# Per-head key norms in a two-layer hybrid decoder: squares transposed by TensorE and summed by VectorE, roots spread by transposes of a broadcast column

**Trace summary.** The page is one execution under the profiler, slowest core; times in us unless marked ns, Lnnn a source line. Parts: engine busy times, 40 slices in busy tenths (PEclk is TensorE's granted clock), DMA queues, the critical chain, the costliest instruction groups (busy, mean ns, idle before and its releaser), DMA issues.

```text
span 703.5 us, 8614 instructions; the slowest of 8 cores (694.6 to 703.5 us)
## 1 busy us (share of the span) xinstructions
PE 622.5 (88%) x3364; PEld 454.9 (65%) x3364; DVE 528.1 (75%) x544; ACT 474.8 (67%) x523; POOL 89.9 (13%) x96
## 2 busy tenths in 40 slices
PE   6969999989999999999998987987977977777686
PEld 6969656667888888856654546655555545555464
DVE  2576889786555555699989989878778777879776
ACT  4546778784666555877677757767656677866674
POOL 2868110002010000010004410000000000100000
PEclk9989999997999999999999999999999999999998
DMA  8586599995011124649999999999999999999992
GB/s 243 164 247 240 208 284 337 334 313 185 14 61 61 61 82 171 247 159 291 322 349 340 337 322 325 345 337 345 332 323 337 347 339 340 327 332 338 342 337 74
DMA packets 29029, 184.50 MB, mean 262 GB/s; under 512 B 3195, under 2 KB 3963, under 8 KB 8637
## 3 DMA queue, kind: packets, MB, share of 16 engines
q1 hardware_dynamic: 28480, 183.51, 78.2%
q10 hardware_dynamic: 509, 0.43, 0.2%
HBM read 183.41 MB, written 0.52 MB: 261 GB/s over the span
## 4 chain that ended last, share of the span: by engine, by line
PE 36%; issue 29%; DMA 14%; DVE 13%; ACT 7%; POOL 1%; POOLq 0%; SPq 0%; ACTq 0%; DVEq 0%
PE banks L500 9%; PE banks L502 9%; PE banks L501 9%; DVE w_lo L1170 9%; DMA w_raw<-in_w_ple 8%; ACT w_hi L882 5%; PE banks L678 3%; DMA w_raw<-in_w_ckv 3%; DMA w_raw<-in_w_bout 2%; PE banks L649 2%; DMA w_raw<-in_w_conv 1%; PE banks L558 1%; PE banks L559 1%; PE banks L666 1%; PE banks L667 1%
## 5 line engine op out<-in xcount | busy, mean ns | idle before, releaser
L1170 DVE TENSOR_TENSOR w_lo<-w_raw,w_hi 128x2048 fp32r<-128x2048 f32 (+2 forms) x171 | 379.7, 2231 | 89.5 <-ACT w_hi L882 88.9
L882 ACT ACTIVATE w_hi<-w_raw 128x2048 fp32r<-128x2048 f32 (+2 forms) x171 | 317.6, 1860 | 121.1 <-DMA w_raw<-in_w_conv 53.2
L558 PE MATMUL banks<-w_hi,u_both 128*128 128x512 f32 x192 | 82.0, 427 | 37.0 <-DVE w_lo L1170 36.4
L559 PE MATMUL banks<-w_lo,u_both 128*128 128x512 f32 x192 | 78.1, 407 | 0.0
L558 PEld LDWEIGHTS banks<-w_hi,u_both 128*128 128x128 f32 x192 | 37.4, 195 | 57.4 <-DVE w_lo L1170 26.7
L500 PE MATMUL banks<-w_hi,u_hi 128*66 128x512 f32 x128 | 51.1, 399 | 3.4 <-DVE w_lo L1170 3.3
L502 PE MATMUL banks<-w_hi,u_lo 128*66 128x512 f32 x128 | 50.4, 393 | 0.0
L501 PE MATMUL banks<-w_lo,u_hi 128*66 128x512 f32 x128 | 50.3, 393 | 0.0
L500 PE MATMUL banks<-w_hi,x_hi 128*128 128x288 f32 x128 | 40.2, 314 | 8.6 <-DVE x_lo L1229 5.4
L559 PEld LDWEIGHTS banks<-w_lo,u_both 128*128 128x128 f32 x192 | 37.7, 196 | 6.8
L501 PE MATMUL banks<-w_lo,x_hi 128*128 128x288 f32 x128 | 39.6, 309 | 0.0
(11 more groups left out here) (267 smaller groups left out, 1300.9 us busy)
## 6 DMA issues: line engine op xcount, KB each, us to landing
w_raw<-in_w_conv SPq DMA_DIRECT2D x64, 1024.0 KB, 10.9
w_raw<-in_w_ple SPq DMA_DIRECT2D x31, 1024.0 KB, 10.8
w_raw<-in_w_gate SPq DMA_DIRECT2D x16, 1024.0 KB, 7.8
w_raw<-in_w_bout SPq DMA_DIRECT2D x16, 1024.0 KB, 10.9
w_raw<-in_w_aout SPq DMA_DIRECT2D x12, 1024.0 KB, 6.3
w_raw<-in_w_kv SPq DMA_DIRECT2D x7, 1024.0 KB, 9.3
w_raw<-in_w_q SPq DMA_DIRECT2D x8, 768.0 KB, 6.9
w_raw<-in_w_ckv SPq DMA_DIRECT2D x8, 576.0 KB, 10.7
```

The source lines that it names most:

```text
L558: pe.matmul(dst, still[0][:, k, :], mh, start=k == 0, stop=False)
L559: mm = pe.matmul(dst, still[0][:, k, :], ml, start=False, stop=k == KT - 1)
L882: act.activation(w_hi[:, s % RING, 0:WIDTH[s]], raw_slot(s), ACT.Copy).then_inc(weights_hi, 1)
L1170: dve.tensor_tensor(w_lo[:, s % RING, 0:WIDTH[s]], raw_slot(s), f32(w_hi[:, s % RING, 0:WIDTH[s]]), ALU.subtract).then_inc(weights_split, 1)
```

**Starting point.**

- time, median of 3: 704.28 us (701.39 to 704.79)
- span of the profiled execution, slowest core: 703.5 us
- spans of the 8 cores: 694.6 to 703.5 us
- TensorE busy: 622.5 us (88%)
- VectorE busy: 528.1 us (75%)
- ScalarE busy: 474.8 us (67%)
- GpSimd busy: 89.9 us (13%)
- attention's pair loop, first key sum to last score: about 165 to 279 us of the span
- DMA share in 340 to 380 us: 1.00, 340 GB/s
- DMA share in 190 to 204 us: 0.24, 76 GB/s

**Task.**

```python
def rmsnorm(x, g):
    x32 = x.astype(jnp.float32)
    y = x32 * lax.rsqrt(jnp.mean(x32 * x32, axis=-1, keepdims=True) + EPS)
    return (y * g.astype(jnp.float32)).astype(x.dtype)
...
    kv = (rmsnorm(c_kv, kv_norm_g) @ w_kv_up).reshape(bsz, s_len, N_HEADS, QK_NOPE + V_HEAD)
    k_nope, v = kv[..., :QK_NOPE], kv[..., QK_NOPE:]
    k_rope_h = jnp.broadcast_to(k_rope[:, :, None, :], (bsz, s_len, N_HEADS, QK_ROPE))
    k = jnp.concatenate([k_nope, k_rope_h], axis=-1)
    q = apply_rope_tail(rmsnorm(q, qn_g), cos, sin)
    k = apply_rope_tail(rmsnorm(k, kn_g), cos, sin)
    o = causal_block_attention(q, k, v).reshape(bsz, s_len, ATT_WIDTH)
```

**Modification.** The squares of each head are turned by four 128x128 transposes into the bank in which this head's scores are made later, and VectorE sums them along the free axis. The products with ones and their bank are gone. VectorE adds the rotary part as before. The root is no longer split: each head's spread is four transposes of a root column broadcast to 66 columns. In a step the squares are turned right after the even head's keys, one step later than the sums were made for the first pair; each head's spread now follows its score instead of preceding it. Waits on semaphores are moved accordingly.

```diff
@@ tensor
-                if h >= 2 and h % 2:
-
-                    pe.wait_ge(var_ready, K_ROOT + h // 2)
...
-            def key_sum(p, m):
-
-                if m == 0:
-                    pe.wait_ge(k_squared, 2 * p + 2)
-
-                    pe.wait_ge(k_split, 2 * p + 2)
-                i, t = divmod(m, TT)
-                mm = pe.matmul(banks[:, SUMS_BANK, m:m + 1], squares[:, i, t * P:(t + 1) * P], ones[:, 0:1],
-                               start=True, stop=True)
-                if m == 2 * TT - 1:
-                    mm.then_inc(sums_done, 1)
-
-            def score(h, p):
-
-
-                between = h % 2 and p < PAIRS
-                i, q = h % 2, slice(0, TOK)
-                pe.wait_ge(r_split, h // 2 + 1)
+            def turn_squares(h):
+
+                i = h % 2
+                pe.wait_ge(k_squared, h + 1)
                 if h >= 2:
 
-                    pe.wait_ge(r_copied, h - 1)
                     pe.wait_ge(scaled, h - 1)
                 for t in range(TT):
-                    dst = banks[q, i, t * P:(t + 1) * P]
-                    pe.matmul(dst, r_hi[:, i * TT + t, :], ident_r[:], start=True, stop=False)
-                    mm = pe.matmul(dst, r_lo[:, i * TT + t, :], ident_r[:], start=False, stop=True)
+                    tok = slice(t * P, (t + 1) * P)
+                    mm = pe.transpose(banks[:, S_BANK + i, tok], squares[:, i, tok], ident[:])
+                mm.then_inc(squares_turned, 1)
+
+            def spread(h):
+
+                i, q = h % 2, slice(0, TOK)
+                pe.wait_ge(root_ready, K_ROOT + h // 2 + 1)
+                if h >= 2:
+
+                    pe.wait_ge(r_copied, h - 1)
+                for t in range(TT):
+                    r = r_k[:, i * TT + t:i * TT + t + 1].to_broadcast([P, TOK])
+                    mm = pe.transpose(banks[q, i, t * P:(t + 1) * P], r, ident[:])
                 mm.then_inc(r_spread, 1)
+
+            def score(h):
+
+                i, q = h % 2, slice(0, TOK)
                 pe.wait_ge(k_split, h + 1)
+                pe.wait_ge(sums_taken, h + 1)
...
-                    if between:
-                        key_sum(p, m)
...
+                if 0 <= p - SCORE_LAG < PAIRS:
+                    turn_squares(2 * (p - SCORE_LAG))
+                    turn_squares(2 * (p - SCORE_LAG) + 1)
                 if 0 <= p - TURN_LAG < PAIRS:
                     turn_probs(2 * (p - TURN_LAG))
...
                 if 0 <= p - SCORE_LAG < PAIRS:
+                    score(2 * (p - SCORE_LAG))
                     if p - 1 in MIX_AT:
 
                         pe.wait_ge(mix_split, (MIX_AT[p - 1] + 1) * LT)
                     if p - 1 in VALUE_AT:
 
                         pe.wait_ge(values_taken, VALUE_AT[p - 1] + 1)
-                    score(2 * (p - SCORE_LAG), p)
-                    score(2 * (p - SCORE_LAG) + 1, p)
-                if p == 0:
-                    for m in range(2 * TT):
-                        key_sum(p, m)
+                    spread(2 * (p - SCORE_LAG))
+                    score(2 * (p - SCORE_LAG) + 1)
+                    spread(2 * (p - SCORE_LAG) + 1)
@@ scalar (round_keys; the split of the root is gone)
-                    act.wait_ge(sums_done, h // 2)
+                    act.wait_ge(squares_turned, h - 1)
...
-                if p < PAIRS:
-                    act.wait_ge(root_ready, K_ROOT + p + 1)
-
-                    act.wait_ge(r_spread, 2 * p)
-                    act.activation(r_hi[:], r_k[:].unsqueeze(2).to_broadcast([P, 2 * TT, TOK]), ACT.Copy).then_inc(
-                        r_hi_done, 1)
@@ vector
+            def sum_keys(p):
+
+                if p:
+                    dve.wait_ge(root_ready, K_ROOT + p)
+                for i in range(2):
+                    dve.wait_ge(squares_turned, 2 * p + i + 1)
+                    dve.tensor_reduce(var_k[:, i, :], banks[:, S_BANK + i, :].rearrange("p (t n) -> p t n", t=TT), AX.X,
+                                      ALU.add).then_inc(sums_taken, 1)
+                dve.wait_ge(sums_taken, 2 * p + 2)
+                dve.scalar_tensor_tensor(var_k[:], var_k[:], 1.0 / QKH, ss_kr[:].unsqueeze(1).to_broadcast([P, 2, TT]),
+                                         ALU.mult, ALU.add).then_inc(var_ready, 1)
...
+                if 0 <= p - SCORE_LAG < PAIRS:
+                    sum_keys(p - SCORE_LAG)
                 if 0 <= p - TURN_LAG < PAIRS:
                     rest_of_probs(2 * (p - TURN_LAG))
...
-                if p < PAIRS:
-                    dve.wait_ge(r_hi_done, p + 1)
-                    dve.tensor_tensor(r_lo[:], r_k[:].unsqueeze(2).to_broadcast([P, 2 * TT, TOK]), f32(r_hi[:]),
-                                      ALU.subtract).then_inc(r_split, 1)
```

More of the change, by code:

```diff
@@ L252, in build @@
              ("kr_tmp", [P, TT, ROPE], F32), ("cq_nat", [P, LORA], F32)],
-            [("gap", 4 * (2 * TT * LORA + 2 * LT * T + 2 * T)), ("r_hi", [P, 2 * TT, TOK], F32R),
-             ("gap", 4 * 3 * HEADS * TOK),
+            [("gap", 4 * (2 * TT * LORA + 2 * LT * T + 2 * T)), ("gap", 4 * (2 * TT + 3 * HEADS) * TOK),
              ("pT_hi", [P, TT, GROUP * TOK], F32R), ("pT_lo", [P, TT, GROUP * TOK], F32R),
              ("scores", [P, 2, T], F32), ("r_wide", [P, 2, T], F32),
-             ("r_lo", [P, 2 * TT, TOK], F32R), ("y_nat", [P, CHUNK], F32),
+             ("gap", 4 * 2 * TT * TOK), ("y_nat", [P, CHUNK], F32),
              ("kT_hi", [P, K_RING, T], F32R), ("kT_lo", [P, K_RING, T], F32R)],
@@ L308, in build @@
         pT_hi, pT_lo, kT_hi, kT_lo = (B[n] for n in ("pT_hi", "pT_lo", "kT_hi", "kT_lo"))
-        scores, r_wide, r_hi, r_lo = (B[n] for n in ("scores", "r_wide", "r_hi", "r_lo"))
+        scores, r_wide = B["scores"], B["r_wide"]
         nat, h1, h1_hi, h1_lo, e_nat, eT = (B[n] for n in ("nat", "h1", "h1_hi", "h1_lo", "e_nat", "eT"))
@@ L317, in build @@
         banks = ctx.enter_context(nc.psum_tensor("banks", [P, 8, 512], F32))
-        K_BANK, SUMS_BANK, S_BANK, U_BANK, IDLE_BANK, E_BANK = 4, 5, 6, 4, 4, 4
+        K_BANK, S_BANK, U_BANK, IDLE_BANK, E_BANK = 4, 6, 4, 4, 4
         STAT_COL = 300
@@ L345, in build @@
         k_done, k_squared, k_hi_done, k_split = sems("k_done", "k_squared", "k_hi_done", "k_split")
-        sums_done, r_hi_done, r_split = sems("sums_done", "r_hi_done", "r_split")
+        squares_turned, sums_taken = sems("squares_turned", "sums_taken")
         r_spread, r_copied = sems("r_spread", "r_copied")
@@ L476, in root @@
                 pool.wait_ge(var_ready, n + 1)
+                if n - K_ROOT in range(1, PAIRS):
+                    pool.wait_ge(r_spread, 2 * (n - K_ROOT))
                 pool.tensor_tensor(dst, src, minus_half[0:rows, 0:src.shape[-1]], ALU.pow).then_inc(root_ready, 1)
@@ L640, in keys @@
                 mm.then_inc(weights_used if h % GROUP == GROUP - 1 else k_done, 1)
-            def key_sum(p, m):
-                if m == 0:
-                    pe.wait_ge(k_squared, 2 * p + 2)
-                    pe.wait_ge(k_split, 2 * p + 2)
-                i, t = divmod(m, TT)
-                mm = pe.matmul(banks[:, SUMS_BANK, m:m + 1], squares[:, i, t * P:(t + 1) * P], ones[:, 0:1],
-                               start=True, stop=True)
-                if m == 2 * TT - 1:
-                    mm.then_inc(sums_done, 1)
-            def score(h, p):
-                between = h % 2 and p < PAIRS
+            def turn_squares(h):
+                i = h % 2
+                pe.wait_ge(k_squared, h + 1)
+                if h >= 2:
+                    pe.wait_ge(scaled, h - 1)
+                for t in range(TT):
[3 more added lines that the diff above has]
+            def spread(h):
                 i, q = h % 2, slice(0, TOK)
-                pe.wait_ge(r_split, h // 2 + 1)
+                pe.wait_ge(root_ready, K_ROOT + h // 2 + 1)
                 if h >= 2:
                     pe.wait_ge(r_copied, h - 1)
-                    pe.wait_ge(scaled, h - 1)
                 for t in range(TT):
-                    dst = banks[q, i, t * P:(t + 1) * P]
-                    pe.matmul(dst, r_hi[:, i * TT + t, :], ident_r[:], start=True, stop=False)
-                    mm = pe.matmul(dst, r_lo[:, i * TT + t, :], ident_r[:], start=False, stop=True)
+                    r = r_k[:, i * TT + t:i * TT + t + 1].to_broadcast([P, TOK])
+                    mm = pe.transpose(banks[q, i, t * P:(t + 1) * P], r, ident[:])
                 mm.then_inc(r_spread, 1)
+            def score(h):
+                i, q = h % 2, slice(0, TOK)
                 pe.wait_ge(k_split, h + 1)
+                pe.wait_ge(sums_taken, h + 1)
                 if h % GROUP == 0:
@@ L678, in score @@
                     mm = pe.matmul(dst, still, moving, start=m == 0, stop=m == len(products) - 1)
-                    if m == len(products) - 1:
-                        mm.then_inc(scores_done, 1)
-                    if between:
-                        key_sum(p, m)
-                if between:
```

(7 more changed lines are left out.)

**Outcome.** Run time went up by 1.1%.

The changed kernel takes 710.28 us (median of 4, 709.63 to 711.0), the kernel before took 702.84 us in the same session (median of 4): the ratio is 1.0109, with a 95% interval of 1.0077 to 1.014. It is slower by 7.4 us. The forecast was 712.5 us. Ratios and their intervals leave out executions in which one die ran at a lower granted clock, so they need not be the quotient of two medians.

A forecast was written before the change was run, and what follows sets the result against it. TensorE was taken as the limit: 16.9 us removed, 20.0 us added, so plain work about 3 us more, plus 5 us of stalls and 1 us of other waits, 9 us slower: 712.5 us, range 706 to 718.

The forecast's parts named there:

- TensorE bounds the stage, and what the stage loses goes into the total: Pair loop: TensorE works without a gap through a step, other engines partly idle; the stage's gain or loss reaches the total.
- Four transposes of 128 columns at 0.87 us: Added on TensorE: the price of four 128-column transposes, 0.87 us, used for turned squares and for spreads.
- Squares 13.9 us, spreads 6.1 us more: Added on TensorE: sixteen heads of turned squares, 13.9 us; each spread 0.38 us longer, sixteen times, 6.1 us; together 20.0 us.
- Key sums taken out of the odd scores, 10.3 us: Removed on TensorE: odd head's score falls from 2.85 to 1.38 us, 1.47 us in seven steps, 10.3 us.
- out of the first step, 4.6 us: Removed on TensorE: the first pair's key sums, standing alone, 3.14 us after 1.49 us of idleness.
- The granted clock given back, 2 us: Behind the first pair's sums: clock at 0.50 for 3.4 us or somewhat more; giving it back is worth about 2 us.
- Stalls of 0.85 us ahead of mix and values in six steps, 5 us: Steps 3 to 8: mix or values wait for ScalarE's copy of the odd spread, about 0.85 us each, 5 us.
- A wait of at most 1 us in the last scoring step: Last scoring step: no keys separate turned squares from the spread needing their root; estimated 1 us or less.
- A short cover in the first scoring step, at most 1 us: First scoring step: short cover between turned squares and the spread needing their root; estimated 1 us or less.
- The forecast's strongest rival: Transposes at today's spread pace, 0.5 us a head: 8 us added against 16.9 removed, with stalls 700.5 us; chance of faster 0.10.

**Why the forecast of the time was right, and which of its steps were wrong.**

The kernel became slower by 1.09% because of new waits of TensorE that the change's order creates, with a low granted clock behind the longest of them, and not because of its transposes. What shows it: the odd head's spread was put ahead of its score, and one split of a weight slot on VectorE behind the last root; with the same transposes, products, copies and sums, the ratio to before went from 1.0109 to 0.9954. The attention stage, from the last turned queries to the last turned outputs in the mean of the eight cores, went from 147.2 to 136.8 us (140.4 before the change). The forecast (slower, 712.5 us, range 706 to 718) held, at 710.28 us, but two errors in its sum went opposite ways: that the time came out so near is in part luck. Its terms added to the 704.28 us of before also give 713.3 us, not the 712.5 us stated.

**TensorE bounds the stage, and what the stage loses goes into the total: right.** The stage grew by 6.8 us and the median time by 7.4 us.

**Four transposes of 128 columns at 0.87 us: wrong by a factor of two.** The forecast took "x8" in the row of the turned latents for four transposes of two instructions each, and the text on the profile ahead of it said so too. It was eight transposes of one instruction: two latent tiles are turned there in a row. The plain products of float32 with the column of ones do take two. The same chain of the kernel before had a turn of four transposes alone, of the rotary part, at half the price:

```profile
116.38 0.44 PE banks L586 x4
```

The changed kernel shows it by counts (duration min/median/max in ns, first and last start):

```profile
L661 PE MATMUL banks<-ident,r_k x64: 269/272/421, 175.5 to 284.6; 128*66 128x128 f32 x64
...
L649 PE MATMUL banks<-ident,squares x64: 270/272/273, 168.7 to 273.6; 128*128 128x128 f32 x64
```

Sixteen heads of four transposes are 64 instructions in each row. A head costs 0.44 us, from the 0.87 us for both heads of a pair in the chain.

**Squares 13.9 us, spreads 6.1 us more: wrong in size, the second also in sign.** The squares take 16 x 0.44 = 7 us. A spread went from 0.49 to about 0.45 us; with it alone put into the kernel before, the kernel took 701.42 us, a ratio of 0.9988 that can't be told from 1. So about 13 us of the 20 us of added work were not there. Added up start to start on one core (core 4), TensorE's time in the stage without its idle gaps fell from 139.2 to 134.9 us, although the forecast had it grow by 3 us.

**Key sums taken out of the odd scores, 10.3 us: right; out of the first step, 4.6 us: in part.** No product with ones is left, and an odd score takes 1.39 us instead of 2.85. Of the 4.6 us, 1.49 us were idle time ahead of the first sums on the slowest core, and that wait was moved rather than removed: now the first score waits for VectorE's first sum, 0.9 us in the mean of the eight cores, where the first sums waited 0.8 us before.

**The granted clock given back, 2 us: it was given back and lost again.** Behind the first keys the windows now read 1.00 instead of 0.50, though on two of the eight cores the clock still fell later in the first scoring step. But in the last scoring step, on all eight, TensorE idled for 4.0 us and the clock then read 0.50, the 1.2 GHz level: six products of a score took 2.80 and 2.43 us instead of 1.39, and a spread 0.85 instead of 0.45, together 2.9 us on the slowest core. The forecast did not see a second place for it.

**Stalls of 0.85 us ahead of mix and values in six steps, 5 us: right.** The odd head's spread stands directly ahead of the mix or the values, which wait for ScalarE's copy of it. Measured were six waits of 0.68 to 0.89 us, 4.6 us in all. With the odd head's spread put ahead of its score, they went and the stage became 5.7 us shorter (ratio 1.0027).

**A wait of at most 1 us in the last scoring step: wrong, the largest miss among the waits.** It was 4.0 us, and 6.9 us with the low clock behind it. It also stood ahead of the score, which waits for the sums in its bank, and not ahead of the spread. The forecast counted what TensorE does between the turned squares and the spread, and not what stands in VectorE's queue ahead of the sums: a weight slot that ScalarE had to round first and VectorE to split (2.29 us). The forecast put VectorE's part off the path; in this step it was the path. With that split moved behind the last root, the waits were 0.4 and 0.9 us, the clock stayed at 1.00, and the stage became 4.9 us shorter (ratio 1.001).

**A short cover in the first scoring step, at most 1 us: right there, and missed in the next two.** The waits for a root in the first three scoring steps are 0.9, 0.7 and 0.4 us, 2.0 us in all. No run took them away (with the odd spread moved, 1.5 us were left), so what that would give was not tried.

**The forecast's strongest rival was nearer to the measured work than the forecast itself.** It had transposes run at the old spread's pace (0.5 us for a head, 8 us added against 16.9 removed) and the kernel take 700.5 us. They do run so, even a little faster. The time came out otherwise because the rival had 5 us of stalls, less than half of the 11 us of waiting that came, with the low clock on top.

In balance, on core 4, whose stage went from 140.6 to 146.6 us: the work was forecast to grow by 3 us and fell by 4.3 us, low clock included; the waits were forecast to grow by 6 us and grew by 10.3 us (1.5 to 11.7 us). The forecast's 9 us lay near the measured 7.4 us because these two errors partly cancel.

**What to carry to other kernels.**

Before a count "xN" in a profile is priced, divide it by the number of operations that the source issues there, and check that one call isn't two. When a result moves from one engine to another, read the queue of the new engine ahead of it, not only the time of the operation: an off-path split of weights became the critical wait. A copy that releases a buffer for the next block of work is better started before this block's last products, so that it runs under them; here one line moved took the ratio from 1.0109 to 1.0027.

**What the runs showed of the hardware.**

A VectorE subtraction with both inputs in SBUF held up GpSimd. GpSimd's power of 128x8 values took 3.62 us when it started 0.17 us behind such a subtraction of 2.29 us, and 1.64 us with the subtraction moved behind it; the subtraction took 2.29 us both times. The Trainium skill, page "SBUF — State Buffer", section "SBUF: two separate sides", says that the port pair that these two share is an exclusive lock, also for a VectorE operation with two SBUF inputs against a GpSimd operation that reads SBUF, and that the loser is blocked. The traces agree for the case that VectorE starts first: the power ended 1.5 us behind the subtraction's end, nearly its whole own duration. The Trainium skill, page "Perfetto Trace Analysis", section "GPSIMD Engine Instruction", warns that spans of GpSimd are unreliable; here TensorE's spread, which waits for the power, started 0.10 us behind its recorded end in both runs, at 274.86 us and 270.96 us, which bears out these two ends.

A float32 transpose through TensorE (128x128, or a column broadcast to 66 columns) shows as one instruction and takes about 0.11 us in a row of them (0.87 us for eight, 0.45 us for four) at the 2.4 GHz level, while a float32 product of 128x128 with one column shows as two instructions (128 for 64 products in the kernel before).

In the changed kernel TensorE idled for 4.0 us ahead of the last pair's scores, and the granted clock fell to 0.50, the 1.2 GHz level, on all eight cores; on the slowest it stayed there for about 7 us. Where the same step idled for 0.4 and then 0.9 us, the clock stayed at 1.00 on all eight. With 0.4 and then 2.9 us of idleness there, it fell on seven cores when only the last sums had been moved, and on four (0, 2, 3 and 5) when the odd spread had been moved too, though the idle times of the eight cores agree within 0.03 us; what decides between these stays open.
